# A two-block transformer kernel: expert weights in rows of 1024 columns, with gate and up of two column blocks in paired units

## The chip, the cores and the metric

One NeuronCore of a Trainium2 chip runs the whole program. The metric is the device time of one execution in microseconds; comparisons are made between medians of runs on one chip.

## The reference

Two blocks run one after the other on 256 tokens of width 1024 in fp32. The second layer of the first block ends in a mixture of eight experts, two for each token; that is where the change lies:

```python
def moe_swiglu(x, w_router, w_gate, w_up, w_down):
    ...
    for e in range(N_EXPERTS):
        h = jax.nn.silu(xf @ w_gate[e]) * (xf @ w_up[e])
        out = out + gates[:, e:e + 1].astype(xf.dtype) * (h @ w_down[e])
    return out.reshape(bsz, t, d)
```

`w_gate[e]` and `w_up[e]` are 1024 x 3584, `w_down[e]` is 3584 x 1024: 44 MB an expert, 352 MB in all. Before this stage come a gated delta net, a dense feed-forward and a windowed attention; after it comes the second block (sparse attention and a linear recurrence, twice).

## The kernel before

**Products in parts.** TensorE multiplies in a format shorter than fp32, so every weight is split in two: ScalarE casts a piece (128 x 1024 numbers) from the landing buffer `raw` to its high part (L2363), and VectorE subtracts that from the piece, which gives the low part (L3256). A product is then three matmuls (`mm3`, L1036 to L1038), or two (`mm2`, L1041 and L1042) where the tokens' own two parts lie side by side in one operand.

**Units.** An expert's 3584 columns are cut in seven blocks of 512. A unit is one expert and one block: gate (8 pieces' worth of 128 rows, as 4 pieces), up (4 pieces), and down (4 pieces). Each chosen expert has its tokens gathered ahead. Six experts are big (up to 128 tokens, `mm3`), two are small (numbers 5 and 6, up to 64 tokens, `mm2`; their two halves are added by a further matmul, `fold`, L2028, after ScalarE has copied the lower half, `bottom`, L2876). The list `UNITS` has 56 units; those of a small expert stand among those of big ones, at places written out by hand.

**The order of the work.** Each engine's program is written out by a loop over n, the number of the unit. TensorE does gate of unit n into PSUM bank 0, up of n into bank 1, turns (transposes) the result of unit n - 1, and does down of unit n - 2. ScalarE makes silu of bank 0 (L2872), VectorE multiplies that with bank 1 (`product`, L4030, which frees bank 1 and is signalled as `hh`), and both split the turned block (L2890, L4039). `claim(b)` makes TensorE wait until the last reader of a bank is done.

**The pieces.** SP loads chunks of two pieces (1 MB) into six slots of `raw`, in the order of use; a slot is free when both its pieces are split. There are nine slots for split pieces. In ScalarE's and VectorE's programs `after(x)` stands for the split of the piece that takes the slot of piece x, nine pieces ahead of TensorE; it waits until x is used. The queues run in order, so where `product` stands among these splits decides when it comes. For a big unit it stands before the split after the last piece of up. For a small unit it stands at the end, behind the four splits that follow its iteration's down:

```python
                if n > 1:
                    down(n - 2)
                if e in SMALLS:
                    product(n)
```

Chunks of gate and up hold 4 x 128 rows and 512 columns, so their rows in HBM are 2 KB long; a chunk of down has whole rows, in pairs, 8 KB.

Of the kernel before, what the change touches and what calls it, by code (L numbers as in the profile page):

```python
# [10 lines left out]
ACT = mybir.ActivationFunctionType  # L11
# [79 lines left out]
class Signals:  # L91
# [185 lines left out]
def _program(nc, ctx, p, out):  # L277
# [354 lines left out]
    COL = {s_: i_ for i_, s_ in enumerate(BIGS + SMALLS)}  # L632
    BEGINS = [0, 1, 5, 2, 3, 6, 4, 7]
    UNITS = [(s_, g_) for s_ in BIGS for g_ in range(7)]
    for s_, places in ((5, (10, 12, 15, 17, 20, 22, 25)), (6, (31, 33, 36, 38, 41, 43, 46))):
        for g_, n_ in enumerate(places):
            UNITS.insert(n_, (s_, g_))
    PREPARE = {}

    def prepare(s_, *places):  # L640
# [26 lines left out]
    def moe_table(W_):  # L667
# [17 lines left out]
    T_moe = moe_table(W)  # L685
    W.bar()
    moe_chunks = len(W.chunks)
    W2 = Weights(MORE_PIECES)
# [134 lines left out]
    def pool_program(gp):  # L823
# [117 lines left out]
        gp.wait_ge(*at("x_away", 0))  # L941
        out_before = None
        for n in range(NS + 1):
            for e, back_ in ((UNITS[n - 3][0], 3), (UNITS[n - 2][0], 2)):
                if n >= back_ and UNITS[n - back_][1] == 6 and e != 7 and (e in SMALLS) == (back_ == 3):
# [79 lines left out]
    def tensor_program(pe):  # L1025
# [946 lines left out]
        def main_experts():  # L1972
# [31 lines left out]
                k.then_inc(*up("p_picked", e))  # L2004
                busy[7] = [("pt", e), ("ids", e)]

            def gate_up(n, q):
                e, g = UNITS[n]
                a = TURN_OF[e]
                for i, x in enumerate(gu[n][4 * q:4 * q + 4]):  # L2010
                    _, w = piece_view(W, x)
                    if g == 0 and q == 0 and i % 2 == 0:
                        pe.wait_ge(*at("lo_g", e, i // 2))
                    pe.wait_ge(*at(lo_name(x), x))
                    if i == 0:
                        claim(q)
                    for j in range(2):
                        kk = 2 * i + j
                        if e in SMALLS:
                            k = mm2(bank[q][:, :], N4.xs[:, kk], sl(w, ALL, j), kk == 0, kk == 7)  # L2020
                        else:
                            k = mm3(bank[q][:, :], sl(N4.xg[a], ALL, kk), sl(w, ALL, j), kk == 0, kk == 7)
# [69 lines left out]

            gather_first(0)
            gather_first(1)
            for n in range(NS + 3):
                small = n < NS and UNITS[n][0] in SMALLS
                if n < NS:
                    gate_up(n, 0)
                if 3 <= n and UNITS[n - 3][1] == 6 and UNITS[n - 3][0] in SMALLS:
                    fold_y(UNITS[n - 3][0])  # L2100
# [4 lines left out]
                if n == NS + 2:  # L2105
# [245 lines left out]
    def scalar_program(a):  # L2351
# [492 lines left out]
        def main_experts():  # L2844
# [21 lines left out]
                a.copy(N4.gs[:, e:e + 1], bank[7][:, 256:257]).then_inc(*up("pt", e))  # L2866

            def silu(n):
                a.wait_ge(*(at("fold", n, 0) if UNITS[n][0] in SMALLS else at("used", gu[n][3])))
                if n > 1:  # L2870
                    a.wait_ge(*at("hh", n - 2))
                a.activation(N4.sg[:, n % 2, :], bank[0][:, :], ACT.Silu).then_inc(*up("sg", n))  # L2872

            def bottom(n, q):
                a.wait_ge(*at("used", gu[n][4 * q + 3]))
# [47 lines left out]
            gather(0, 0)  # L2923
            gather(0, 1)
            fits = None
            for n in range(NS + 1):
                small = n < NS and UNITS[n][0] in SMALLS
                if n == 8:
                    a.wait_ge(*at("flag"))
                    fits = a.value_load(B2.fits[0:1, :])  # L2930
                if n < NS:
                    for x in gu[n][0:3]:
                        after(x)
                    if small:
# [4 lines left out]
                if n < NS and not small:  # L2939
                    silu(n)  # L2940
                if 3 <= n and UNITS[n - 3][1] == 6 and UNITS[n - 3][0] in SMALLS:
                    a.wait_ge(*at("y_fold", UNITS[n - 3][0], 1))
                    y_out(UNITS[n - 3][0], 2, 64)
                for e, hf in prepared(n, "gather"):
                    gather(e, hf)
                if n < NS:
                    for x in gu[n][4:7]:
                        after(x)
                    if small:
                        bottom(n, 1)  # L2950
                    after(gu[n][7])
                if n > 2:
                    tick()
                if n:
                    turn(n - 1)
                for e, _ in prepared(n, "picked"):
                    picked(e)
                if small:
# [289 lines left out]
    def vector_program(v):  # L3248
# [744 lines left out]
        def main_experts():  # L3993
# [30 lines left out]

            def product(n):
                v.wait_ge(*at("sg", n))
                v.wait_ge(*(at("fold", n, 1) if UNITS[n][0] in SMALLS else at("used", gu[n][7])))
                if n > 1:
                    v.wait_ge(*at("h_turned", n - 2))
                v.tensor_tensor(N4.hh[:, n % 2, :], N4.sg[:, n % 2, :], bank[1][:, :], ALU.mult).then_inc(*up("hh", n))  # L4030

            def turn(n):
                v.wait_ge(*at("hi_h", n))
# [33 lines left out]
            route_ends()  # L4067
            ordering = order_steps()
            fits = None
            for n in range(NS + 1):  # L4070
                e, g = UNITS[n] if n < NS else (NE, 0)
                if n == 8:
                    v.wait_ge(*at("flag"))
                    fits = v.value_load(B2.fits[0:1, :])
                if n < NS:
                    for x in gu[n][0:4]:
                        after(x)
                if e == NE - 1 and g in (4, 5):
                    residual(g - 4)
                for s, hf in prepared(n, "gather"):  # L4080
                    gather(s, hf)
                if n == 1:
                    ids(0)
                for s, _ in prepared(n, "picks"):
                    picks(s)
                if n < NS:
                    for x in gu[n][4:6]:
                        after(x)
                    if n == 0:
                        product(n)  # L4090
                    after(gu[n][6])
                    if n and e not in SMALLS:
                        product(n)
                    after(gu[n][7])
                if n > 2:
                    tick()
                if n:
                    turn(n - 1)
                for s, _ in prepared(n, "picked"):
                    ids(s)  # L4100
                if n > 1:
                    down(n - 2)
                if e in SMALLS:
                    product(n)
                next(ordering, None)

            def last(between=None):
# [486 lines left out]
```

## Time and profile before

| | |
|---|---|
| median of 3 runs | 2117.64 us (2116.14 to 2118.65) |
| the profiled execution | 2114.0 us, of which the span is 2112.2 us |
| TensorE busy | 2052.2 us, 97% of the span |
| VectorE busy | 1737.3 us, 82% |
| ScalarE busy | 1502.0 us, 71% |
| GpSimd busy | 391.2 us, 19% |
| DMA | 564.04 MB, mean 267 GB/s |
| loads of expert weights | 3 x 112 chunks of 1 MB |

The page cuts the span in 40 slices of 52.8 us. Shares are averages over stages with different limits. The expert stage runs from about 480 to 1415 us. Matmuls are pipelined, and a row of the timeline gives each some 0.39 us while the next one starts 0.23 us later; so starts are subtracted here and not durations added. "<-" names what ended the idle time ahead of an instruction.

### The profile page before, as it was taken

How to read it: one execution, taken by the hardware profiler on the slowest of the kernel's cores; microseconds unless marked ns; L12 is line 12 of the kernel's file. 1: busy time of each engine (PE TensorE's matmuls, PEld its weight loads, DVE VectorE, ACT ScalarE, POOL GpSimd, SP SyncE). 2: the span in 40 equal slices, each digit the busy share in tenths (PEclk: the TensorE clock that was granted, in tenths of full speed). 3: DMA queues.
4: the chain of work that ended last, by engine and by line, in shares of the span. 5: the costliest groups of instructions: out<-in, count | busy, mean ns of one | idle time of the engine just before them, and what ended most of it. 6: DMA issues, size and time to landing. Idle time of an engine off the chain costs nothing.

```text
span 2112.2 us, 32754 instructions
## 1 busy us (share of the span) xinstructions
PE 2052.2 (97%) x12419; PEld 1771.1 (84%) x12419; DVE 1737.3 (82%) x2218; ACT 1502.0 (71%) x2051; POOL 391.2 (19%) x358
## 2 busy tenths in 40 slices
PE   9999999989999999999999999999999999999998
PEld 8888888868878777778787778879899888999887
DVE  6757766879999999999999999886699666689775
ACT  5644444567878888788888888776578845668964
POOL 1611000001001000000000000000658600367820
PEclk9999999999999999999999999999999999999999
DMA  8225955428999999999999999985656465655561
GB/s 290 91 72 156 282 188 179 163 92 319 382 351 390 397 398 391 397 397 386 399 398 389 397 398 395 390 310 170 196 180 190 149 229 180 191 173 182 168 218 57
DMA packets 282955, 564.04 MB, mean 267 GB/s; under 512 B 19600, under 2 KB 113576, under 8 KB 268456
## 3 DMA queue, kind: packets, MB, share of 16 engines
q1 hardware_dynamic: 270992, 527.60, 69.6%
q0 software_dynamic: 11696, 34.24, 5.7%
q8 instruction: 101, 1.65, 0.3%
q14 instruction: 62, 0.51, 0.1%
q10 hardware_dynamic: 104, 0.04, 0.0%
HBM read 548.32 MB, written 13.50 MB: 266 GB/s over the span
## 4 chain that ended last, share of the span: by engine, by line
PE 72%; DVE 12%; DMA 11%; ACT 3%; issue 1%; SPq 0%; ACTq 0%; DVEq 0%
PE bank L1036 18%; PE bank L1038 18%; PE bank L1037 18%; DMA raw<-in_moe_w_gate_dram 6%; DMA raw<-in_moe_w_up_dram 5%; DVE parts L3256 4%; PE bank L1638 4%; DVE fast L3256 3%; PE bank L1639 2%; PE bank L1046 2%; PE bank L2230 1%; PE bank L1041 1%; PE bank L1042 1%; PE bank L1217 1%; ACT parts L2363 1%
## 5 line engine op out<-in xcount | busy, mean ns | idle before, releaser
L3256 DVE TENSOR_TENSOR parts<-raw,parts 128x1024 fp32r<-128x1024 f32 x701 | 845.5, 1231 | 268.8 <-ACT parts L2363 264.0
L2363 ACT CAST parts<-raw 128x1024 fp32r<-128x1024 f32 x701 | 721.6, 1046 | 388.1 <-PE bank L1038 242.7
L3256 DVE TENSOR_TENSOR fast<-raw,fast 128x1024 fp32r<-128x1024 f32 x302 | 356.1, 1216 | 18.1 <-ACT fast L2363 15.2
L2363 ACT CAST fast<-raw 128x1024 fp32r<-128x1024 f32 x302 | 309.6, 1049 | 70.9 <-PE bank L1038 24.1
L1036 PE MATMUL bank<-parts,cols 128*128 128x512 f32 x740 | 297.5, 402 | 15.9 <-DVE parts L3256 8.1
L1036 PE MATMUL bank<-cols,parts 128*128 128x256 f32 x1040 | 300.9, 289 | 0.0
L1037 PE MATMUL bank<-cols,parts 128*128 128x256 f32 x1040 | 295.2, 284 | 0.0
L1038 PE MATMUL bank<-cols,parts 128*128 128x256 f32 x1040 | 295.0, 284 | 0.0
L1038 PE MATMUL bank<-parts,cols 128*128 128x512 f32 x740 | 290.9, 393 | 0.0
L1037 PE MATMUL bank<-parts,cols 128*128 128x512 f32 x740 | 290.2, 392 | 0.0
L1036 PEld LDWEIGHTS bank<-cols,parts 128*128 128x128 f32 x1040 | 199.6, 192 | 4.0 <-issue 2.6
L1037 PEld LDWEIGHTS bank<-cols,parts 128*128 128x128 f32 x1040 | 199.7, 192 | 0.6
L1038 PEld LDWEIGHTS bank<-cols,parts 128*128 128x128 f32 x1040 | 199.8, 192 | 0.0
L1036 PEld LDWEIGHTS bank<-parts,cols 128*128 128x128 f32 x740 | 140.1, 189 | 51.7 <-issue 16.9
L1038 PEld LDWEIGHTS bank<-parts,cols 128*128 128x128 f32 x740 | 139.9, 189 | 30.3
L1037 PEld LDWEIGHTS bank<-parts,cols 128*128 128x128 f32 x740 | 140.4, 190 | 27.4
L995 POOL TENSOR_SCALAR work<-work 88x255 f32<-88x255 f32 (+2 forms) x96 | 135.0, 1414 | 4.7
L1036 PE MATMUL bank<-parts,fast 128*128 128x512 f32 x318 | 125.9, 396 | 0.0
L1038 PE MATMUL bank<-parts,fast 128*128 128x512 f32 x318 | 124.2, 390 | 0.0
L1037 PE MATMUL bank<-parts,fast 128*128 128x512 f32 x318 | 124.0, 390 | 0.0
L1036 PE MATMUL bank<-fast,cols 128*128 128x512 f32 x284 | 112.2, 395 | 7.4 <-DVE parts L3256 6.2
L1638 PE MATMUL bank<-cols,parts 128*128 128x512 f32 x336 | 118.9, 399 | 0.0
(491 smaller groups left out, 3665.6 us busy)
## 6 DMA issues: line engine op xcount, KB each, us to landing
raw<-in_moe_w_gate_dram SPq DMA_DIRECT2D x112, 1024.0 KB, 12.0
raw<-in_moe_w_up_dram SPq DMA_DIRECT2D x112, 1024.0 KB, 11.6
raw<-in_moe_w_down_dram SPq DMA_DIRECT2D x112, 1024.0 KB, 11.8
raw<-in_w_in_dram SPq DMA_DIRECT2D x76, 1024.0 KB, 5.3
raw<-in_a_w_in_dram SPq DMA_DIRECT2D x11, 1024.0 KB, 11.4
raw<-in_ffn_w_gate_dram SPq DMA_DIRECT2D x11, 1024.0 KB, 5.5
raw<-in_ffn_w_up_dram SPq DMA_DIRECT2D x11, 1024.0 KB, 5.7
raw<-in_ffn_w_down_dram SPq DMA_DIRECT2D x11, 1024.0 KB, 5.0
```

The costliest lines, as they stand in the source:

```text
L995: k = gp.tensor_scalar(L2.AA[:, h + j, 0:T - s], L2.XS[:, h + j, 0:T - s], prm[:, c:c + 1], None, ALU.mult)
L1036: pe.matmul(o, l[0], r[0], start=start, stop=False)
L1037: pe.matmul(o, l[0], r[1], start=False, stop=False)
L1038: return pe.matmul(o, l[1], r[0], start=False, stop=stop)
L1041: pe.matmul(o, both, r[0], start=start, stop=False)
L1042: return pe.matmul(o, both, r[1], start=False, stop=stop)
L1046: return pe.transpose(o, i, ident[0:n, 0:n])
L1217: k = pe.matmul(o[rs, 64 * j:64 * j + 64], l[rs, j, :], r[rs, j, :], start=True, stop=True)
L1638: pe.matmul(bank[b][:, :], w[0][:, k], XT_both[:, k, :], start=k == 0, stop=False, skip_group_check=True)
L1639: k_ = pe.matmul(bank[b][:, 0:T], w[1][:, k], XT[0][:, k], start=False, stop=k == 7, skip_group_check=True)
L2363: a.copy(dst[0], src).then_inc(*up(o + "hi", x))
L3256: v.tensor_tensor(dst[1], src, dst[0].bitcast(F32), ALU.subtract).then_inc(*up(o + "lo", x))
```

## The change

Two neighbouring units of one expert make a pair, "a" and "b"; the seventh block of an expert stays alone ("one"). In a pair, unit a holds the gate of both column blocks and unit b the up of both, in chunks of 2 x 128 rows and 1024 columns, so that rows in HBM are 4 KB long. Each piece is used in both halves: j = 0 goes to bank 0, j = 1 to bank 1. The silus of both are made in unit a, the products of both in unit b. The transposes of a unit come two units later instead of one, its down three instead of two. The places of the small experts' units are moved so that pairs stay together: the units of expert 5 stand at 11, 12, 16, 17, 20, 21 and 24 instead of 10, 12, 15, 17, 20, 22 and 25; those of expert 6 at 32, 33, 37, 38, 41, 42 and 45. The number of chunks, pieces, matmuls and splits stays.

```diff
-    for s_, places in ((5, (10, 12, 15, 17, 20, 22, 25)), (6, (31, 33, 36, 38, 41, 43, 46))):
+    for s_, places in ((5, (11, 12, 16, 17, 20, 21, 24)), (6, (32, 33, 37, 38, 41, 42, 45))):
...
+    KIND = ["one" if g_ == 6 else "ab"[g_ % 2] for s_, g_ in UNITS]
...
+    def unit_pieces(n):
+        e, g = UNITS[n]
+        if KIND[n] != "one":
+            mine = []
+            for k0 in range(0, 8, 2):
+                src = chosen_rows(W, "moe_w_gate" if KIND[n] == "a" else "moe_w_up", e, lambda w, k=k0, c=1024 * (g // 2): rows_of(w, k, k + 2)[:, :, c:c + 1024])
+                mine += W.chunk((2, 1024), [(whole, src)], [one(i) for i in range(2)])
+            return mine
...
+            if n == NS + 1:
+                last = down_pieces(W, NS - 1)
+            if n >= 3:
+                dn.append(last if n == NS + 2 else down_pieces(W, n - 3))
...
                     for j in range(2):
-                        kk = 2 * i + j
+                        if KIND[n] == "one":
+                            q, kk, wj = i // 4, 2 * (i % 4) + j, sl(w, ALL, j)
+                            first = i % 4 == 0 and j == 0
+                        else:
+                            q, kk, wj = j, i, sl(w, ALL, 0, slice(512 * j, 512 * j + 512))
+                            first = i == 0
+                        if first:
+                            claim(q)
...
-                busy[q] = ("sg", n) if q == 0 else ("hh", n)
+                if KIND[n] == "one":
+                    busy[part] = ("hh", n) if part else ("sg", n)
+                elif part:
+                    busy[0], busy[1] = (("sg", n), ("sg", n + 1)) if KIND[n] == "a" else (("hh", n - 1), ("hh", n))
...
-                if 1 <= n <= NS:
-                    turn(n - 1)
+                if 2 <= n <= NS + 1:
+                    turn(n - 2)
...
-                    if j in (1, 3):
-                        fold(n, j // 2)
-                if 2 <= n <= NS + 1:
-                    down(n - 2, folds if small else None)
+                    if j in (1, 2):
+                        fold(n, j - 1)
+                if 3 <= n <= NS + 2:
+                    down(n - 3, folds if small else None)
...
-                if n > 1:
-                    down(n - 2)
+                if n < NS and KIND[n] == "a":
+                    silu(n)
+                    silu(n + 1)
+                if n > 2:
+                    down(n - 3)
...
+            def products_of(n):
+                if KIND[n] == "b":
+                    product(n - 1)
+                if KIND[n] != "a":
+                    product(n)
...
-                if n > 1:
-                    down(n - 2)
+                if n > 2:
+                    down(n - 3)
                 if e in SMALLS:
-                    product(n)
+                    products_of(n)
```

VectorE's queue at the first small unit, expert 5, block 0, as it stood before. L3256 is a split, L4039 the split of a turned block, L4030 a product; the last is the small unit's, and the row after it belongs to the next unit's gate.

```order
L3256 TENSOR_TENSOR fast<-raw,fast 128x1024 [waits s_hi] x4
L3256 TENSOR_TENSOR parts<-raw,parts 128x1024 [waits s_hi] x5
L3256 TENSOR_TENSOR fast<-raw,fast 128x1024 [waits s_hi] x3
L4039 TENSOR_TENSOR fast<-bank6,fast 128x512 [waits s_act_expert]
L3256 TENSOR_TENSOR fast<-raw,fast 128x1024 [waits s_hi]
L3256 TENSOR_TENSOR parts<-raw,parts 128x1024 [waits s_hi] x3
L4030 TENSOR_TENSOR work<-work,bank1 128x512 [waits s_pe_expert,s_act_expert]
L3256 TENSOR_TENSOR parts<-raw,parts 128x1024 [waits s_hi] x2
```

The same queue now, from the turned block of the first small unit of the pair (blocks 0 and 1 of expert 5) to the next big unit. L3305, L4095 and L4080 are the lines that were L3256, L4039 and L4030.

```order
L4095 TENSOR_TENSOR fast<-bank6,fast 128x512 [waits s_act_expert]
L3305 TENSOR_TENSOR parts<-raw,parts 128x1024 [waits s_hi] x4
L3305 TENSOR_TENSOR fast<-raw,fast 128x1024 [waits s_hi] x4
L3305 TENSOR_TENSOR parts<-raw,parts 128x1024 [waits s_hi] x4
L4095 TENSOR_TENSOR fast<-bank6,fast 128x512 [waits s_act_expert]
L3305 TENSOR_TENSOR parts<-raw,parts 128x1024 [waits s_hi]
L3305 TENSOR_TENSOR fast<-raw,fast 128x1024 [waits s_hi] x3
L4080 TENSOR_TENSOR work<-work,bank0 128x512 [waits s_pe_expert,s_act_expert]
L4080 TENSOR_TENSOR work<-work,bank1 128x512 [waits s_pe_expert,s_act_expert]
L3305 TENSOR_TENSOR fast<-raw,fast 128x1024 [waits s_hi]
```

One product behind a small unit's last four splits has become two, of both banks, behind the four splits of a pair's second unit; none stands between the two units of the pair.

TensorE's queue at the end of the same small unit before: the last matmuls of down (bank 5), the fold of bank 1, and the first of the next unit's gate. `s_act_expert` is ScalarE's signal (silu), `s_lo` VectorE's (a piece is split); `s_dve_expert`, which comes further down with the first matmul of up, is VectorE's product.

```order
L1036 MATMUL bank5<-fast 128x512
L1037 MATMUL bank5<-fast 128x512
L1038 MATMUL bank5<-fast 128x512
L2028 MATMUL bank1<-fast 128x512 [waits s_act_expert]
L1036 MATMUL bank0<-fast,cols 128x512 [waits s_act_expert,s_lo]
L1037 MATMUL bank0<-fast,cols 128x512
L1038 MATMUL bank0<-fast,cols 128x512
```

And now, at the end of the pair's second unit, down, and then the first piece of the next pair's gate:

```order
L1065 MATMUL bank5<-fast 128x512
L1066 MATMUL bank5<-fast 128x512
L1067 MATMUL bank5<-fast 128x512
L1065 MATMUL bank0<-fast,cols 128x512 [waits s_dve_expert,s_lo]
L1066 MATMUL bank0<-fast,cols 128x512
L1067 MATMUL bank0<-fast,cols 128x512
L1065 MATMUL bank1<-fast,cols 128x512 [waits s_dve_expert]
L1066 MATMUL bank1<-fast,cols 128x512
L1067 MATMUL bank1<-fast,cols 128x512
```

The wait for the product has moved from the first matmul of up to the first matmul of gate, four pieces earlier, and stands on both banks.

## Rows read from the trace of the kernel before

**Rows 1.** The page: TensorE's busy time, and VectorE and DMA in 40 slices.
```profile
PE 2052.2 (97%) x12419; PEld 1771.1 (84%) x12419; DVE 1737.3 (82%) x2218; ACT 1502.0 (71%) x2051; POOL 391.2 (19%) x358
...
DVE  6757766879999999999999999886699666689775
...
DMA  8225955428999999999999999985656465655561
```

**Rows 2.** Windows of the expert stage: busy time, granted clock, DMA share, rate.
```profile
core 0: us, PE busy (x) PEld busy (x) DVE busy (x) ACT busy (x) POOL busy (x), PEclk, DMA share, GB/s
500.00:652.00 152.00, 146.15 (x660) 120.78 (x660) 147.74 (x197) 119.66 (x136) 10.31 (x4) 0.98 0.99 368
...
1286.00:1400.00 114.00, 114.00 (x517) 94.84 (x516) 104.49 (x100) 92.04 (x102) 3.78 (x3) 1.00 1.04 393
652.00:1286.00 634.00, 609.06 (x2730) 499.44 (x2729) 595.85 (x579) 532.21 (x602) 15.46 (x10) 0.99 1.04 396
```

**Rows 3.** TensorE's waits, 652 to 1286 us: total us, times, longest.
```profile
PE bank L1036 <- DVE parts L3256: 13.6, 8, 1.9
PE bank L2028 <- ACT fast L2876: 4.9, 5, 1.5
PE bank L1036 <- DVE fast L3256: 3.8, 3, 1.8
PE bank L1036 <- DVE work L4030: 2.5, 5, 0.5
```

**Rows 4.** ScalarE's waits in the same stretch.
```profile
ACT parts L2363 <- DMA raw<-in_moe_w_up_dram: 18.4, 25, 3.3
...
ACT fast L2363 <- DMA raw<-in_moe_w_up_dram: 5.8, 10, 0.9
```

**Rows 5.** TensorE's timeline at unit (5,0): start us, us, instruction.
```profile
646.17 0.63 PE L1046 MATMUL bank<-work 128*128 128x128 f32 x4
...
652.11 0.39 PE L1041 MATMUL bank<-parts,fast 128*128 128x512 f32 x1
...
662.59 0.39 PE L2028 MATMUL bank<-fast 128*128 128x512 f32 x1
...
665.77 0.39 PE L1036 MATMUL bank<-fast,cols 128*128 128x512 f32 x1
```

**Rows 6.** Windows at falls of the clock; columns as in rows 2.
```profile
588.40:592.20 3.80, 0.01 (x1) 0.03 (x1) 3.80 (x5) 2.14 (x4) 0.00 (x0) 0.80 1.06 401
592.20:597.50 5.30, 5.30 (x15) 4.33 (x16) 5.30 (x6) 1.20 (x2) 0.00 (x0) 0.50 0.99 366
826.22:829.63 3.41, 3.41 (x10) 2.63 (x9) 3.41 (x3) 3.19 (x4) 0.00 (x0) 0.50 1.00 410
```

**Rows 7.** DMA in 1271.5 to 1277.5 us, and in 1385 to 1393 us.
```profile
DMA packets 1170, 2.33 MB, mean 388 GB/s; under 512 B 35, under 2 KB 35, under 8 KB 1169
...
DMA packets 466, 3.38 MB, mean 422 GB/s; under 512 B 54, under 2 KB 54, under 8 KB 54
```

**Rows 8.** VectorE's timeline at unit (5,0), and one product at 781 us.
```profile
647.28 0.68 DVE L4030 TENSOR_TENSOR work<-work,bank 128x512 f32<-128x512 f32 x1
...
668.00 1.22 DVE L3256 TENSOR_TENSOR fast<-raw,fast 128x1024 fp32r<-128x1024 f32 x1
669.14 0.68 DVE L4030 TENSOR_TENSOR work<-work,bank 128x512 f32<-128x512 f32 x1
669.74 2.35 DVE L3256 TENSOR_TENSOR fast<-raw,fast 128x1024 fp32r<-128x1024 f32 x2
...
780.92 0.68 DVE L4030 TENSOR_TENSOR work<-work,bank 128x512 f32<-128x512 f32 x1
```

**Rows 9.** TensorE's timeline at 781 us, with the idle time and its releaser.
```profile
781.75 0.47 PE L1036 MATMUL bank<-parts,cols 128*128 128x512 f32 x1 [0.49 <-DVE work L4030]
```

**Rows 10.** ScalarE's timeline at unit (5,0): the silu.
```profile
663.02 0.60 ACT L2872 ACTIVATE work<-bank 128x512 f32<-128x512 f32 x1
```

More of the change, by code:

```diff
@@ L634, in _program @@
     UNITS = [(s_, g_) for s_ in BIGS for g_ in range(7)]
-    for s_, places in ((5, (10, 12, 15, 17, 20, 22, 25)), (6, (31, 33, 36, 38, 41, 43, 46))):
+    for s_, places in ((5, (11, 12, 16, 17, 20, 21, 24)), (6, (32, 33, 37, 38, 41, 42, 45))):
         for g_, n_ in enumerate(places):
             UNITS.insert(n_, (s_, g_))
+    KIND = ["one" if g_ == 6 else "ab"[g_ % 2] for s_, g_ in UNITS]
+    assert all(UNITS[n_ + 1] == (s_, g_ + 1) for n_, (s_, g_) in enumerate(UNITS) if KIND[n_] == "a")
     PREPARE = {}
@@ L684, in moe_table, with main_table @@
         return gu, dn
-    T_moe = moe_table(W)
+    def unit_pieces(n):
[6 more added lines that the diff above has]
+            return mine
+        mine = []
+        for name in ("moe_w_gate", "moe_w_up"):
+            for kh in range(2):
+                src = chosen_rows(W, name, e, lambda w, k=4 * kh, c=512 * g: rows_of(w, k, k + 4)[:, :, c:c + 512])
+                mine += W.chunk((4, 512), [(whole, src)], [two(i) for i in range(2)])
+        return mine
+    def main_table():
+        gu, dn = [], []
+        for n in range(NS + 3):
+            if n < NS:
+                gu.append(unit_pieces(n))
+                W.used(*gu[-1])
+            if n == NS + 1:
+                last = down_pieces(W, NS - 1)
+            if n >= 3:
+                dn.append(last if n == NS + 2 else down_pieces(W, n - 3))
+                W.used(*dn[-1])
+        return gu, dn
+    T_moe = main_table()
     W.bar()
@@ L943, in pool_program @@
         for n in range(NS + 1):
-            for e, back_ in ((UNITS[n - 3][0], 3), (UNITS[n - 2][0], 2)):
-                if n >= back_ and UNITS[n - back_][1] == 6 and e != 7 and (e in SMALLS) == (back_ == 3):
+            for e, back_ in ((UNITS[n - 4][0], 4), (UNITS[n - 3][0], 3)):
+                if n >= back_ and UNITS[n - back_][1] == 6 and e != 7 and (e in SMALLS) == (back_ == 4):
                     rows_out(e, out_before)
@@ L2094, in main_experts @@
             gather_first(1)
-            for n in range(NS + 3):
+            for n in range(NS + 4):
                 small = n < NS and UNITS[n][0] in SMALLS
@@ L2104, in main_experts @@
                     picked(0)
-                if n == NS + 2:
+                if n == NS + 3:
                     scatter_last(NE - 1)
@@ L2925, in main_experts @@
             fits = None
-            for n in range(NS + 1):
+            for n in range(NS + 2):
                 small = n < NS and UNITS[n][0] in SMALLS
@@ L2933, in main_experts @@
                         after(x)
-                    if small:
+                    if small and KIND[n] == "one":
                         bottom(n, 0)
@@ L2938, in main_experts @@
                     picked(0)
-                if n < NS and not small:
+                if n < NS and not small and KIND[n] == "one":
                     silu(n)
-                if 3 <= n and UNITS[n - 3][1] == 6 and UNITS[n - 3][0] in SMALLS:
-                    a.wait_ge(*at("y_fold", UNITS[n - 3][0], 1))
-                    y_out(UNITS[n - 3][0], 2, 64)
+                if 4 <= n < NS and UNITS[n - 4][1] == 6 and UNITS[n - 4][0] in SMALLS:
+                    a.wait_ge(*at("y_fold", UNITS[n - 4][0], 1))
+                    y_out(UNITS[n - 4][0], 2, 64)
                 for e, hf in prepared(n, "gather"):
@@ L2949, in main_experts @@
                     if small:
+                        if KIND[n] != "one":
+                            bottom(n, 0)
                         bottom(n, 1)
@@ L2953, in main_experts @@
                     tick()
-                if n:
-                    turn(n - 1)
+                if n > 1:
+                    turn(n - 2)
                 for e, _ in prepared(n, "picked"):
                     picked(e)
-                if small:
+                if small and KIND[n] == "one":
                     silu(n)
-                if n > 1:
-                    down(n - 2)
+                if n < NS and KIND[n] == "a":
[3 more added lines that the diff above has]
+                    down(n - 3)
             return fits, lambda between=None: down(NS - 1, between)
@@ L4069, in main_experts @@
             fits = None
-            for n in range(NS + 1):
+            for n in range(NS + 2):
                 e, g = UNITS[n] if n < NS else (NE, 0)
@@ L4086, in main_experts @@
                 if n < NS:
-                    for x in gu[n][4:6]:
+                    for x in gu[n][4:7]:
                         after(x)
-                    if n == 0:
-                        product(n)
-                    after(gu[n][6])
-                    if n and e not in SMALLS:
-                        product(n)
+                    if e not in SMALLS:
+                        products_of(n)
                     after(gu[n][7])
@@ L4096, in main_experts @@
                     tick()
-                if n:
-                    turn(n - 1)
+                if n > 1:
+                    turn(n - 2)
                 for s, _ in prepared(n, "picked"):
                     ids(s)
-                if n > 1:
-                    down(n - 2)
+                if n > 2:
+                    down(n - 3)
                 if e in SMALLS:
-                    product(n)
+                    products_of(n)
                 next(ordering, None)
```

36 lines of the change are left out of this document (21 added, 15 removed).

## The prediction

> **What bounds the kernel now.** I read the page first: TensorE is busy 97% of the span, and from slice 9 to slice 24 the DMA row and the VectorE row stand at 9 too [rows 1]. That is the expert stage, the only place the change touches, so everything below is read there. The windows split it [rows 2]. From 652 to 1286 us, where the units of the two small experts stand among those of the big ones, the sixteen DMA engines are busy without a break (share 1.04, 396 GB/s) and TensorE is idle 634.0 - 609.1 = 24.9 us. From 1286 to 1400 us, big units alone, TensorE is never idle. The waits of TensorE between 652 and 1286 us add to 13.6 + 4.9 + 3.8 + 2.5 = 24.8 us [rows 3]; behind them stand ScalarE's casts, which wait for the chunks (six kinds of such waits, 18.4 us the largest, 5.8 the smallest, 78.4 in all [rows 4]). So with small units among the big ones the stream of weights sets the pace: 6 chunks of 1.049 MB a unit at 396 GB/s are 15.9 us. TensorE needs 16.9 for a big unit (transposes and the 24 matmuls of down 652.11 - 646.17 = 5.9 us [rows 5], and 48 matmuls at the same 0.23) and, with 48 matmuls in all, some 12 for a small one.
>
> What faster chunks can give is therefore bounded by TensorE's own idle time there, 24.8 us, and by the clock that it cost: four times in this stretch the granted clock falls to 0.50 (1.2 GHz) for 3.4 us after TensorE had waited [rows 6], at most 1.7 us each.
>
> **Part 1, rows of 1024 columns: what the transfers gain.** A stretch in which nearly all packets are 2 KB moves 388 GB/s; one of 8 KB packets, the down chunks, moves 422 [rows 7]. Per engine that is 16 x 2048 / 388 = 84.5 ns and 16 x 8192 / 422 = 310.6 ns a packet; on the line between them a 4 KB packet takes 159.8 ns, 410 GB/s. Before, a unit has 4.19 MB at 388 and 2.10 at 422: 15.77 us. After, six of seven column blocks have their gate and up in 4 KB packets: 3.60 MB at 410, 0.60 at 388, 2.10 at 422: 15.28 us. So 0.49 us a unit, for the 40 units that 634 us hold 19.6 us, if DMA sets the pace everywhere. Bounds: nothing, if 4 KB goes like 2 KB; 0.74 us a unit (30 us), if it goes like 8 KB. Either way it can only take TensorE's 24.8 us of waits.
>
> **Part 2, both banks claimed at once: what it adds.** This is the step that I think decides. Before, gate fills bank 0 and up fills bank 1, so the multiplication silu x up, which frees bank 1, has the next unit's gate (four pieces, 5.5 us) to finish in. After, the gates of a pair claim bank 0 and bank 1 with their first piece, and so they wait for the products of the unit before. After a big unit this costs nothing: the product starts at 647.28 [rows 8], 1.1 us after TensorE has gone on from up to the transposes [rows 5], a second one adds 0.6, and TensorE has transposes and down in between, 5.9 us.
>
> After a small unit it is different, since VectorE's products stand behind the four splits of that unit's down in its queue (the order shows it). The trace has the very case, unit (5,0), the first of expert 5, where DMA is not late. TensorE starts its gate at 652.11 and the next unit's gate at 665.77, 13.66 us later [rows 5]. VectorE starts the product at 669.14 and ends it at 669.82 [rows 8]. Five times in the stretch the product came even later than the four pieces covered: 0.5 us each [rows 3], one of them at 781.75, 0.15 us after a product that began at 780.92 and took 0.68 [rows 8, 9]. Under the new claim TensorE would have stood from 665.77 until 669.97: 4.2 us for one small unit.
>
> For a pair of small units it is longer. VectorE needs for a unit 12 splits at 1.14 (start to start, 668.00 to 669.14), 0.6 for the product (669.14 to 669.74 [rows 8]) and as much for the split of the turned block, of the same shape: 14.9 us, against TensorE's 13.66, so the second unit adds 1.2. ScalarE adds something: in (5,0) its silu stood at 663.02, right behind the fold of bank 0 at 662.59 [rows 5, 10], and four casts followed; now a second silu (0.60) waits for a fold that is one down piece (1.4) later, with those four casts and VectorE behind it. Between 0 and 2.0 us of that comes through; I take 0.9. A pair: 4.2 + 1.2 + 0.9 = 6.3 us.
>
> The list of units gives eight such places: four pairs (units 11 and 12, 16 and 17, 32 and 33, 37 and 38) at 6.3; two pairs (20 and 21, 41 and 42) one of whose downs is a small unit's, 16 matmuls for 24, so that TensorE arrives 1.8 earlier, at 8.1; and the two last small units (24 and 45), lone and with such a down, at 4.2 + 1.8 = 6.0. Together 25.2 + 16.2 + 12.0 = 53.4 us. Bounds: 8 x 4.2 = 33.6, if the pairs cost no more than the single case in the trace, and 61, with all of the 2.0.
>
> The Trainium skill, "Perfetto Trace Analysis", section Matmuls under "Optimizing Tensor Performance", says that independent matmul groups should rotate through different PSUM banks so that the evacuation of one overlaps the next group's matmuls. The trace agrees: as long as the next group has another bank, the late product costs 0.5 us [rows 3].
>
> **Part 3, the clock.** After the one long wait in the stage, 3.8 us before 592.20, the clock stays at 0.50 for 5.3 us of work [rows 6], a loss of 2.65. A hold of six takes more of such a dip within itself; I take 1.5 for each of eight, bounds 0 and 2.65, and give back the four dips of before: 12 - 6.8 = +5 us.
>
> **Edits with no cost that I can see.** Turn and down a unit later: TensorE's, VectorE's and ScalarE's instructions keep their number; the end of the stage has three downs left instead of two, where TensorE is busy anyway [rows 2]; at its start VectorE sets the pace (147.7 of 152 us [rows 2]) and has its work in the same number. If that cover were gone it would be one turn, 0.4 us, and one down, 5.5, once. SP issues the same 336 chunks, four of one matrix in a row. GpSimd's adding of an expert's rows comes a unit later, in a queue that is busy 15 of 634 us.
>
> **The sum.** Waits that go, -24.8; holds that come, +53.4; clock, +5: +34 us. The profiled execution is 2114.0 us, 3.6 below the median of the runs, 2117.64; the added time is put on the median: 2151 us, slower by 1.6%. After it the stage is no longer bound by DMA: 634 us become some 667, and the stream falls to about 376 GB/s.
>
> **Rivals.** (1) *DMA still sets the pace and the holds are only waits that it would have had anyway.* For it: DMA is at 1.04 all through [rows 2], and a TensorE that is held finds nine split pieces ready. Against it: VectorE is busy 595.9 of 634 us [rows 2], so it cannot catch up after a hold either, and the case of (5,0) has no wait for DMA before its last split. It gives 19.6 us: 2098, faster by 0.9%. A stretch with fewer than 2.5 us of hold at each place (24.8 less 5 for what remains, over eight) decides for it. The Trainium skill, "DMA: Bandwidth & Descriptors", section "iDMA fabric", gives 408.7 GB/s for a core's load stream from SP in 1 MiB DMAs with 4 KiB rows; by that figure a unit would gain 0.46 us in place of 0.49, an estimate. (2) *Holds at the low bound, no further cost of the clock*: 33.6 - 24.8 - 6.8 = +2 us, 2120, no difference that can be told. (3) *The old waits stay in part beside the holds*, since ScalarE still copies the small units' lower halves ahead of the folds, and the clock costs its 2.65: 53.4 - 12.4 + 21.2 - 6.8 = +55, 2173.
>
> **How the numbers follow.** A measurement of this kernel can tell about 0.2% (4.2 us) from no change. My forecast and rival 3 are slower: 0.62 and 0.18. Rival 2 has 0.08. Rival 1 has 0.12: it needs the claim of the second bank to be harmless, against the case in the trace. The range reaches from 2113, which takes in rival 2, to 2178, past rival 3; about 0.12 is left out below and 0.05 above. Faster 0.12, same 0.08, slower 0.80.
>
> **What would show it.** In the profile of the changed kernel: TensorE's waits for VectorE's product (one line, was 2.5 us) at about eight places, 4 to 8 us each and 40 to 60 in all, each before the first gate matmul after small units; the waits for split pieces nearly gone; in the small stretch a DMA share below 1 and less than 390 GB/s, with half as many 2 KB packets or fewer; eight or so falls of the clock in place of four; big units at 16 to 17 us as before. The forecast is wrong if these waits sum to under 25 us, or if the stream rises above 405 GB/s.

## The result and the profile after

The changed kernel takes 2160.18 us (median of 4 runs, 2158.22 to 2165.67); the kernel before took 2117.15 beside it (4 runs, 2116.14 to 2118.65). The ratio is 1.0207, with a 95% interval of 1.0186 to 1.0227: slower by 43.0 us. The forecast was 2151, with a range of 2113 to 2178.

The profiled execution of the changed kernel is the slowest of its four, 2165.67 us, 5.5 above the median. It has a wait of TensorE for GpSimd behind the expert stage, in a line that the change doesn't touch, which the profile of the kernel before doesn't have. Of the experiments below only number 6 shows it, again in the slowest of its runs, so it is kept out of the ledger. TensorE's waits from 1458 us on begin with it (us in total, times, longest):

```profile
PE bank L2269 <- POOL work L1028: 5.6, 1, 5.6
```

The page, to be held against [rows 1]:

```profile
PE 2063.9 (95%) x12419; PEld 1780.8 (82%) x12419; DVE 1747.2 (81%) x2218; ACT 1509.4 (70%) x2051; POOL 390.3 (18%) x358
...
DVE  6757766879999888899898889986699676689765
...
DMA packets 233803, 564.04 MB, mean 261 GB/s; under 512 B 19600, under 2 KB 113576, under 8 KB 219304
```

All engines execute as many instructions as before. VectorE's row, all nines in the stage before, has eights now: it stands at times. TensorE is busy 2063.9 us instead of 2052.2 with the same 12,419 matmuls, so some of them went slower. The packets fell from 282,955 to 233,803, by 49,152: every two of 98,304 packets of 2 KB became one of 4 KB, six of seven column blocks, as the change says.

Windows of the stage, in the columns of [rows 2]:

```profile
652.00:1286.00 634.00, 582.86 (x2567) 478.75 (x2566) 567.45 (x549) 507.71 (x573) 17.22 (x11) 0.95 0.99 378
1318.00:1400.00 82.00, 82.00 (x371) 68.14 (x371) 76.60 (x72) 68.72 (x75) 3.84 (x3) 1.00 1.01 379
```

Where small units stand among the big ones, TensorE is now idle 634.0 - 582.9 = 51.1 us, before 24.9; the stream has fallen from 396 to 378 GB/s, though its packets are longer. With big units alone TensorE is never idle, as before. What it waits for in the first window (total us, times, longest), against [rows 3]:

```profile
PE bank L1065 <- DVE work L4080: 47.6, 8, 6.4
PE bank L2067 <- ACT fast L2920: 3.4, 4, 1.7
PE bank L1070 <- DVE fast L3305: 0.2, 1, 0.2
```

L4080 is `product`, L1065 the first matmul of `mm3`, L2067 `fold`, L2920 `bottom`, L3305 VectorE's split, L2402 ScalarE's cast, L2916 silu. The waits for split pieces, 17.4 us before, are 0.2. ScalarE's waits for chunks, 78.4 us in [rows 4], are nearly gone as well:

```profile
ACT parts L2402 <- DMA raw<-in_moe_w_gate_dram: 1.4, 3, 0.6
...
ACT fast L2402 <- DMA raw<-in_moe_w_up_dram: 0.7, 2, 0.5
ACT fast L2402 <- DMA raw<-in_moe_w_gate_dram: 0.5, 2, 0.3
```

So the stream no longer binds. In its place stand eight holds by one VectorE instruction. The first of them, after units 11 and 12, in VectorE's timeline and then TensorE's (start us, us; the bracket is the idle time and its releaser):

```profile
698.58 0.69 DVE L4095 TENSOR_TENSOR fast<-bank,fast 128x512 fp32r<-128x512 f32 x1
699.18 1.22 DVE L3305 TENSOR_TENSOR parts<-raw,parts 128x1024 fp32r<-128x1024 f32 x1
700.31 3.50 DVE L3305 TENSOR_TENSOR fast<-raw,fast 128x1024 fp32r<-128x1024 f32 x3
703.72 1.29 DVE L4080 TENSOR_TENSOR work<-work,bank 128x512 f32<-128x512 f32 x2
```

```profile
704.55 0.76 PE L1065 MATMUL bank<-fast,cols 128*128 128x512 f32 x1 [6.00 <-DVE work L4080]
705.12 0.63 PE L1066 MATMUL bank<-fast,cols 128*128 128x512 f32 x1
705.54 0.63 PE L1067 MATMUL bank<-fast,cols 128*128 128x512 f32 x1
```

VectorE makes the split of the turned block, then four splits of pieces that TensorE doesn't need yet, then the two products, and 0.15 us after the first product's end TensorE goes on. It had stood 6.00 us, and its matmuls then start 0.43 us apart instead of 0.23: the clock has fallen. The other seven holds are alike: the longest after the lone unit 24, the shortest after the pair 41 and 42:

```profile
910.51 0.80 PE L1065 MATMUL bank<-fast,cols 128*128 128x512 f32 x1 [6.45 <-DVE work L4080]
```

```profile
1214.86 0.76 PE L1065 MATMUL bank<-fast,cols 128*128 128x512 f32 x1 [5.27 <-DVE work L4080]
```

Each hold has a fall of the clock with it, and the start of the stage has one more. Windows laid on these nine falls, of which the first two, the longest and the sum are shown (second number: TensorE's busy time; the third from the end is the granted clock):

```profile
500.40:503.81 3.41, 3.41 (x8) 2.71 (x9) 3.24 (x8) 0.82 (x2) 0.00 (x0) 0.51 1.03 410
701.70:708.53 6.83, 3.98 (x10) 3.13 (x10) 3.30 (x4) 1.04 (x1) 0.00 (x0) 0.50 1.03 409
...
1264.90:1275.14 10.24, 6.02 (x14) 4.76 (x15) 6.09 (x7) 2.67 (x3) 0.00 (x0) 0.50 1.01 388
sum 61.45, PE 42.03 PEld 33.37 DVE 32.14 ACT 11.55 POOL 0.00; mean PE 4.67 PEld 3.71 DVE 3.57 ACT 1.28 POOL 0.00
```

TensorE worked 42.0 us at 1.2 GHz. At half the pace that is 21.0 lost, where before it was (4 x 3.41 + 5.30) / 2 = 9.5 [rows 6]. Both are upper estimates, as the starts are 0.43 us apart for 0.23, less than twice as far.

At the stage's start (480 to 652 us) TensorE's waits were 3.8 + 1.4 + 0.7 = 5.9 us before. After:

```profile
PE bank L1065 <- ACT work L2916: 7.5, 3, 4.4
PE bank L2032 <- DVE cols L4072: 2.2, 1, 2.2
PE bank L1065 <- DVE work L4080: 1.7, 1, 1.7
```

These are 11.4 us. The longest, 4.42 us ahead of 500.34, is that of unit 1 (the up of the first pair, counted from 0) for the two silus of units 0 and 1. ScalarE's timeline shows how they came to be late:

```profile
497.25 1.04 ACT L2402 CAST fast<-raw 128x1024 fp32r<-128x1024 f32 x1 [1.58 <-DMA raw<-in_moe_w_gate_dram]
498.31 1.28 ACT L2916 ACT_TABLE_LOAD   x1
499.60 1.09 ACT L2916 ACTIVATE work<-bank 128x512 f32<-128x512 f32 x2
```

They stand behind eight casts, the last of which waits for a chunk of the next pair, and need a table load first. Before, the first silu stood behind four casts and began at 490.60 us, with the same table load, while TensorE had the other bank to go on with.

**The ledger.** Waits in the small stretch 51.2 - 24.8 = +26.4 us, at the start 11.4 - 5.9 = +5.5. What the clock cost is seen best in TensorE's busy time over the whole stage, from the first gate matmul to the matmuls that spread the last expert's rows over the tokens; first before, then after:

```profile
482.48:1415.66 933.18, 901.74 (x4052) 741.78 (x4050) 875.56 (x911) 766.68 (x863) 35.94 (x30) 0.99 1.03 389
```

```profile
484.76:1458.33 973.57, 910.29 (x4052) 749.65 (x4050) 883.34 (x911) 774.41 (x863) 30.63 (x30) 0.97 0.98 373
```

The same 4,052 matmuls take 910.3 - 901.7 = +8.6 us, less than the 21.0 - 9.5 = 11.5 of the upper estimates. Together +40.5, and the stage is 973.6 - 933.2 = 40.4 us longer. The medians differ by 43.0; the two profiled executions differ by 51.7, of which 2.3 lie ahead of the stage and 9.0 behind it.

### The profile page after: what moved, and what is told of

The parts are those of the page before. It is cut to its first block, busy times and chain, and to the rows that moved or that the text cites. A ratio compares the mean times of both kernels' runs of the same rounds, so it can differ in the third digit from the quotient of the medians.

```text
span 2163.9 us, 32722 instructions
## 1 busy us (share of the span) xinstructions
PE 2063.9 (95%) x12419; PEld 1780.8 (82%) x12419; DVE 1747.2 (81%) x2218; ACT 1509.4 (70%) x2051; POOL 390.3 (18%) x358
## 2 busy tenths in 40 slices
DMA packets 233803, 564.04 MB, mean 261 GB/s; under 512 B 19600, under 2 KB 113576, under 8 KB 219304
## 4 chain that ended last, share of the span: by engine, by line
PE 71%; DVE 14%; POOL 6%; issue 3%; DMA 3%; ACT 2%; SPq 1%; DVEq 0%; ACTq 0%; POOLq 0%
PE bank L1065 19%; PE bank L1067 18%; PE bank L1066 18%; DVE parts L3305 6%; DVE fast L3305 4%; PE bank L1667 4%; POOL work L1024 3%; PE bank L1075 2%; PE bank L1668 2%; POOL work L1028 2%; PE bank L1246 1%; DMA work<-in_w_ig_dram 1%; PE bank L1070 1%; PE bank L1071 1%; POOL work L1019 1%
## 5 line engine op out<-in xcount | busy, mean ns | idle before, releaser
L3305 DVE TENSOR_TENSOR parts<-raw,parts 128x1024 fp32r<-128x1024 f32 x701 | 848.8, 1234 | 274.9 <-ACT parts L2402 261.4
L2402 ACT CAST parts<-raw 128x1024 fp32r<-128x1024 f32 x701 | 724.2, 1047 | 379.4 <-PE bank L1067 297.5
L3305 DVE TENSOR_TENSOR fast<-raw,fast 128x1024 fp32r<-128x1024 f32 x302 | 358.2, 1220 | 53.1 <-ACT fast L2402 43.1
L2402 ACT CAST fast<-raw 128x1024 fp32r<-128x1024 f32 x302 | 310.6, 1050 | 112.7 <-PE bank L1067 109.0
L1065 PE MATMUL bank<-cols,parts 128*128 128x256 f32 x1040 | 300.5, 289 | 0.0
L1065 PE MATMUL bank<-parts,cols 128*128 128x512 f32 x718 | 289.4, 403 | 2.7 <-ACT work L2916 1.4
L1066 PE MATMUL bank<-parts,cols 128*128 128x512 f32 x718 | 282.9, 394 | 0.0
L1067 PE MATMUL bank<-parts,cols 128*128 128x512 f32 x718 | 282.8, 394 | 0.0
L1065 PEld LDWEIGHTS bank<-cols,parts 128*128 128x128 f32 x1040 | 199.3, 192 | 4.0 <-issue 2.0
L1065 PE MATMUL bank<-fast,cols 128*128 128x512 f32 x306 | 126.8, 414 | 55.5 <-DVE work L4080 49.3
L1065 PEld LDWEIGHTS bank<-parts,cols 128*128 128x128 f32 x718 | 137.5, 191 | 34.4 <-issue 4.7
L1067 PEld LDWEIGHTS bank<-parts,cols 128*128 128x128 f32 x718 | 136.8, 190 | 29.6
L1066 PEld LDWEIGHTS bank<-parts,cols 128*128 128x128 f32 x718 | 137.3, 191 | 27.8
L1065 PE MATMUL bank<-parts,fast 128*128 128x512 f32 x344 | 136.5, 397 | 0.0
L1067 PE MATMUL bank<-parts,fast 128*128 128x512 f32 x344 | 134.2, 390 | 0.0
L1066 PE MATMUL bank<-parts,fast 128*128 128x512 f32 x344 | 133.9, 389 | 0.0
L1067 PE MATMUL bank<-fast,cols 128*128 128x512 f32 x306 | 124.2, 406 | 0.0
```

The costliest lines, as they stand in the source:

```text
L1065: pe.matmul(o, l[0], r[0], start=start, stop=False)
L1066: pe.matmul(o, l[0], r[1], start=False, stop=False)
L1067: return pe.matmul(o, l[1], r[0], start=False, stop=stop)
L2402: a.copy(dst[0], src).then_inc(*up(o + "hi", x))
L3305: v.tensor_tensor(dst[1], src, dst[0].bitcast(F32), ALU.subtract).then_inc(*up(o + "lo", x))
```

## The experiments

The theory: the holds come from the place of the products in VectorE's queue, behind four splits, now that both banks are claimed with a pair's first piece; longer rows would have given some 20 us by themselves. The rivals: longer rows give nothing or do harm; the new places of the small units cost the time; the holds as such are cheap and the clock costs it.

**1. The new order with rows of 2 KB.** Each 1 MB chunk of the changed kernel is filled from as many bytes in rows of 512 columns, so that wrong weights are multiplied.

```diff
-                src = chosen_rows(W, ..., e, lambda w, k=k0, c=1024 * (g // 2): rows_of(w, k, k + 2)[:, :, c:c + 1024])
-                mine += W.chunk((2, 1024), [(whole, src)], [one(i) for i in range(2)])
+                src = chosen_rows(W, ..., e, lambda w, k=4 * (k0 // 4), c=1024 * (g // 2) + 256 * (k0 % 4): rows_of(w, k, k + 4)[:, :, c:c + 512])
+                mine += W.chunk((2, 1024), [(narrow, src)], [one(i) for i in range(2)])
```

> The changed kernel's order with transfers of 2 KB rows as before (each chunk of gate and up takes 4 x 128 rows of 512 columns into the same place, so wrong weights are multiplied; all else is kept). Theory of the holds: the order alone costs the time, and its stage needs only 376 GB/s, which 2 KB rows give (396): 2160 us, the same as the changed kernel within 5, with eight waits for the product of 5 to 6.5 us. Rival, that the 4 KB rows cost it: 2117 to 2125 us.

Measured: 2157.88 us (2155.95 to 2160.79), 1.019 of before (1.0173 to 1.0207). TensorE's waits from 652 to 1286 us, and then the window:

```profile
PE bank L1069 <- DVE work L4084: 43.6, 8, 6.5
PE bank L2071 <- ACT fast L2924: 6.8, 6, 1.8
```

```profile
652.00:1286.00 634.00, 583.61 (x2562) 479.48 (x2561) 567.03 (x549) 507.64 (x571) 17.23 (x11) 0.95 1.01 377
```

The same eight holds and the same stream as with 4 KB rows. In the new order the length of the rows is worth nothing that can be told, and the loss is all there without it.

**2. The old order with rows of 4 KB.** The kernel before, with six of seven blocks' gate and up chunks filled from rows of 1024 columns; here too wrong weights are multiplied.

```diff
+                        if W_ is W and g < 6:
+                            src = chosen_rows(W_, name, e, lambda w, k=4 * (g % 2) + 2 * kh, c=1024 * (g // 2): rows_of(w, k, k + 2)[:, :, c:c + 1024])
+                            mine += W_.chunk((4, 512), [(wide, src)], [two(i) for i in range(2)])
+                            continue
```

> The order of before with transfers of 4 KB rows (chunks of gate and up of blocks 0 to 5 take 2 x 128 rows of 1024 columns into the same place, so wrong weights are multiplied). Theory: DMA sets the pace of the order of before among the small units, 410 GB/s in place of 388 for these packets give up to 19.6 us, less what TensorE's other waits keep: 2098 to 2108 us, the waits for split pieces (17.4 us) down to a third. Rival, that 4 KB packets go no faster: 2117 us, 396 GB/s as before.

Measured: 2096.08 us (2093.62 to 2097.49), 0.9897 (0.988 to 0.9913): 20.7 us faster than before, and 2 us under the range expected.

```profile
PE bank L1044 <- DVE parts L3264: 8.0, 8, 1.8
PE bank L1044 <- DVE work L4038: 4.3, 8, 0.9
PE bank L1044 <- DVE fast L3264: 1.4, 1, 1.4
PE bank L2036 <- ACT fast L2884: 0.8, 1, 0.8
```

```profile
652.00:1286.00 634.00, 619.39 (x2812) 510.11 (x2811) 609.82 (x596) 549.67 (x621) 17.09 (x11) 1.00 1.03 407
```

The stream rose from 396 to 407 GB/s, the waits fell from 24.8 to 14.5, and the granted clock is 1.00. The rows are worth what their packets promised, where the order lets TensorE take it. The stage, 933.2 us before, takes 914.7: of the 18.5 us, 10.6 are waits of TensorE and 7.9 its busy time (893.9 for 901.7), as the clock falls less often.

**3. Products ahead of the four splits.** The changed kernel with two statements exchanged in VectorE's loop.

```diff
-                if n > 2:
-                    down(n - 3)
                 if e in SMALLS:
                     products_of(n)
+                if n > 2:
+                    down(n - 3)
```

> The changed kernel, but in a small unit's iteration VectorE makes the products ahead of the four splits that follow down, not behind them. Theory of the holds: each of the eight waits loses four splits of 1.14 us, 4.6 us, so 47.6 us become 11 to 15 and most falls of the clock go: 2160 - 36 - 8 = 2116 us, 2108 to 2124. Rival (the wait is for something else than the place of the product, such as ScalarE's copies of the lower halves): 2150 us or more.

Measured: 2110.62 us (6 runs, 2106.29 to 2111.36), 0.9964 (0.9952 to 0.9977): 49.6 us less than the changed kernel, and faster than before. The place of the first hold in VectorE's timeline and TensorE's:

```profile
699.76 0.68 DVE L4095 TENSOR_TENSOR fast<-bank,fast 128x512 fp32r<-128x512 f32 x1
700.37 1.27 DVE L4080 TENSOR_TENSOR work<-work,bank 128x512 f32<-128x512 f32 x2
701.56 1.22 DVE L3305 TENSOR_TENSOR parts<-raw,parts 128x1024 fp32r<-128x1024 f32 x1
```

```profile
701.19 0.47 PE L1065 MATMUL bank<-fast,cols 128*128 128x512 f32 x1 [1.46 <-DVE work L4080]
```

The hold is 1.46 us for 6.00: the 4.54 that went are the four splits (703.72 - 699.18 = 4.54). The matmuls behind it run at full clock. Over the window the eight waits for the product add to 7.7 us, and TensorE now waits about as long (8.2 us, six times) for `bottom`. The same VectorE work in another place in the queue makes the difference.

**4. The new places alone.** The kernel before, with the small units at the changed kernel's places.

```diff
-    for s_, places in ((5, (10, 12, 15, 17, 20, 22, 25)), (6, (31, 33, 36, 38, 41, 43, 46))):
+    for s_, places in ((5, (11, 12, 16, 17, 20, 21, 24)), (6, (32, 33, 37, 38, 41, 42, 45))):
```

> The kernel before, but with the small units at the places of the change, two of them next to each other; no pairs, 2 KB rows, turns one unit later as before. Theory of the holds: the claim of both banks is the cause, not the places; here up alone waits for the product, and the gate of a small unit covers 3.6 us of it: 2117 to 2126 us. Rival, that small units side by side starve TensorE by themselves: 2140 us or more.

Measured: 2120.46 us (10 runs, 2116.98 to 2122.51), 1.0013 (1.0004 to 1.0023). The new places, with two small units in a row, cost 3.7 us in the old order. They are not the cause of the 43.

**5. The holds filled with work.** 22 further matmuls into a bank that nobody reads then, ahead of each of the eight claims; the products stay where they are.

```diff
+                if 0 < n < NS and UNITS[n - 1][0] in SMALLS and KIND[n - 1] != "a":
+                    claim(6)
+                    for _ in range(22):
+                        pe.matmul(bank[6][:, :], N4.fold_m, N4.fold_in[0], start=True, stop=True)
```

> The changed kernel with 22 extra matmuls (5.0 us, their result is never read) on TensorE after each of the eight small places, ahead of the wait for the product. Theory: the end of each wait is set by VectorE, so it comes no later; what goes is the fall of the clock that follows (19 us of the 21 us of work lost at 1.2 GHz in the stage of the changed kernel): 2142 us, 2138 to 2150, with one or two falls in the stage in place of nine, and eight waits of about 1 us. Rival (the slow matmuls after a wait are hidden, since VectorE or DMA would hold TensorE up there anyway): 2156 to 2162 us.

Measured: 2143.8 us (2138.99 to 2145.66), 1.013 (1.0115 to 1.0145): 16.4 us less than the changed kernel, with 8 x 22 x 0.23 = 40 us more work for TensorE. The window:

```profile
652.00:1286.00 634.00, 622.63 (x2822) 512.65 (x2821) 583.51 (x566) 520.98 (x586) 17.23 (x11) 1.00 1.01 387
```

The granted clock is 1.00 for 0.95. The added work gives the kernel nothing but the clock, so the falls behind the holds cost the changed kernel some 16 us. The busy time in the stage agrees: it is 932.9 us, without the 39.9 of the added matmuls 893.0, which is 17.3 under the changed kernel's 910.3.

**6. Products behind two of the four splits.**

```diff
-                if n > 2:
-                    down(n - 3)
                 if e in SMALLS:
-                    products_of(n)
+                    for i, x in enumerate(dn[n - 3]):
+                        if i == 2:
+                            products_of(n)
+                        after(x)
+                elif n > 2:
+                    down(n - 3)
```

> The changed kernel with the small units' products behind two of the four splits. Theory: the wait follows the place in VectorE's queue, 1.14 us a split: eight waits of 3.4 to 4 us (30 us in all), falls of the clock shorter: 2132 to 2142 us, in the middle between 2160 and 2111. Rival (something else ends the waits, and the gain of products first came from another place): near one of the two ends.

Measured: 2137.43 us (2135.47 to 2145.79), 1.0094 (1.0079 to 1.0108). The waits for the product, from 652 to 1286 us:

```profile
PE bank L1065 <- DVE work L4080: 27.5, 8, 4.2
```

47.6, 27.5 and 7.7 us with four, two and no splits ahead: 20 for each two splits, eight times 2.3 being 18. The time follows, 2160, 2137, 2111. The clock's part doesn't: TensorE's busy time in the stage is 910.3, 912.5 and 897.0 us in the profiled executions. There holds of 2.9 to 4.2 us cost as much in slow matmuls as those of 5.3 to 6.5, though the falls were expected to be shorter.

**7. The first expert's units single.** Experiment 3, with the units of expert 0 in the old order of gate and up, one bank each.

```diff
-    KIND = ["one" if g_ == 6 else "ab"[g_ % 2] for s_, g_ in UNITS]
+    KIND = ["one" if g_ == 6 or s_ == 0 else "ab"[g_ % 2] for s_, g_ in UNITS]
```

> Products first as in e3, and the first expert's seven units all single (gate and then up of one block, 2 KB rows), so that the four waits at the start of the stage, 9 us in e3, where no down stands between gate and up, fall back to the 2 us of before. Theory: TensorE bounds the stage there, so these come off one for one, and 1.7 us of the clock: 2101 to 2104 us. Rival (VectorE sets the pace at the start, as the prediction had it, and the waits are covered): 2109 to 2112 us.

Measured: 2105.4 us (5 runs, 2103.51 to 2109.16), 0.995 (0.9937 to 0.9963), a little above what was expected. TensorE's waits from 480 to 652 us:

```profile
PE bank L2032 <- DVE cols L4072: 3.8, 1, 3.8
PE bank L1065 <- DVE work L4080: 2.4, 3, 1.0
PE bank L1065 <- DVE parts L3305: 0.7, 1, 0.7
```

The waits for silu, 7.3 us in experiment 3, are gone; 1.6 of them came back in the wait of L2032, which is at its 3.8 of before. The start's waits were 11.2 and are 6.9; the medians differ by 5.2, with some runs of the two overlapping, and the profiled stages by 6.4 (927.4 and 921.0). With experiment 8, which can't be told from it, this is the best version that computes the reference: 11.5 us under the kernel before, 55 under the changed one.

**8. Folds one piece later.** Experiment 7, with both folds one piece further into a down that is a small unit's, where TensorE still waited for `bottom`.

```diff
-                    if j in (1, 2):
-                        fold(n, j - 1)
+                    first = 2 if UNITS[n - 3][0] in SMALLS else 1
+                    if j in (first, first + 1):
+                        fold(n, j - first)
```

> As e7, and the folds of a small unit whose iteration has a small unit's down stand one piece later, so that ScalarE's copies of the lower halves (8.2 us of waits in e3) are ready. Theory: 2 to 4 us less than e7, 2098 to 2101. Rival (the later fold delays silu and product by as much): the same as e7 within 2 us or slower.

Measured: 2106.11 us (6 runs, 2100.53 to 2114.07), 0.9954 (0.9937 to 0.9972): no difference from experiment 7, and my expectation missed. The waits from 652 to 1286 us:

```profile
PE bank L1065 <- DVE work L4081: 7.3, 8, 1.5
PE bank L2067 <- ACT fast L2921: 4.6, 5, 1.7
PE bank L1065 <- DVE parts L3306: 3.8, 2, 2.5
PE bank L1070 <- DVE parts L3306: 2.2, 2, 1.1
```

The folds wait 4.6 us for 7.1, but the split pieces 6.0 for 3.1, and the product 7.3 for 6.4: what one wait gave, the others took. That DMA stands behind these was not separated further.

## Why the prediction held, and where it didn't

The time lies 9 us above the forecast, within the range. Step by step:

- **What bounds the kernel: right.** The stream set the pace between 652 and 1286 us; experiment 2 changes the transfers alone and the time falls.
- **Part 1, the rows: right.** 0.49 us a unit, 19.6 us in all, was the estimate; experiment 2 gave 20.7, in part as waits and in part through the clock. From 690 to 694 us the changed kernel moves hardly anything but 4 KB packets, at 411 GB/s, where the line between 2 and 8 KB gave 410:

```profile
DMA packets 428, 1.64 MB, mean 411 GB/s; under 512 B 27, under 2 KB 27, under 8 KB 428
```

  The Trainium skill, "DMA: Bandwidth & Descriptors", section "iDMA fabric", has 408.7 GB/s for a core's load stream with such rows; this row agrees within 0.6%. "Waits that go, -24.8" was a little large: 3.6 us remained, at the folds (3.4) and a split piece.
- **Part 2, the holds: right in mechanism and places, a little large in size.** Eight holds were predicted, 53.4 us; there are eight, 47.6. The four full pairs took 6.00, 5.70, 5.62 and 6.01 where 6.3 stood, the lone units 6.45 and 6.27 where 6.0 stood. The two pairs with a small unit's down took 6.26 and 5.27 where 8.1 stood: of the 1.8 us that TensorE was to arrive earlier it spent 1.21 and 1.69 waiting at the fold of the pair's second unit. So 2.9 of the 3.6 us of waits that stayed came off these two holds.
- **Part 3, the clock: under-sized.** I took 1.5 us for each hold and +5 in all. The eight falls hold 42.03 - 3.41 = 38.6 us of work, at most 19.3 lost or 2.4 each; experiment 5 gives 16.4 in the medians and 17.3 in busy time, some 2 each, and the stage's busy time +8.6 against before. My argument, that a hold of six takes more of a fall within itself, failed, since the falls grow too: the four of before last 3.41 us each, as the one in [rows 6] at 826.22, whereas those with the holds last up to 10.24.
- **"Edits with no cost that I can see": wrong for the stage's start.** I held VectorE to be the bound there, with its work in the same number. What came late was ScalarE's silu: in a pair both silus stand behind eight casts, up to one for the next pair, while TensorE, with no turn or down yet to do, has only unit 1, whose first piece claims both banks. The waits rose by 5.5 us. Experiment 7 takes this apart and gets 5.2 us back. The step asked which engine is busy in the stretch; it should have asked which banks the first matmul of unit 1 waits for.
- **The sum.** +34 against 43.0: clock +3.6, start +5.5, waits that stayed +3.6, less 5.8 of holds too many, is 6.9 of the 9. That makes the 40.4 by which the profiled stage grew; the other 2 us no term accounts for. The number came as near as it did partly by luck: holds taken too large made up for a start taken at nothing.
- **Rival 1 (2098): the holds are only waits that would have come anyway.** It fell, since VectorE doesn't catch up; yet its number is nearly that of experiment 2, where there are no holds. **Rival 2 (2120)** fell with holds of 6 instead of 4.2. **Rival 3 (2173)** had both too large, the clock's loss (21.2 us for the holds) and the waits that remain (12.4).
- **The signs looked for:** eight waits of 5.27 to 6.45 us, 47.6 in sum; 0.2 for split pieces; 0.99 and 378 GB/s; one seventh of the 2 KB packets; eight falls: all as said. So the expected gain was not lost to contention. The holds gave the stream so much time that TensorE had nothing left to win from it, which is why experiment 1 and the changed kernel take the same.

Experiment 3 also bears on the rule of the Trainium skill named ahead ("Perfetto Trace Analysis", section Matmuls under "Optimizing Tensor Performance"). With the same banks claimed at the same point, the wait is 1.46 us for 6.00: here the evacuation's place in its queue decided how long the claim of the two banks waited.

## What to carry to other kernels

When an edit makes a matmul claim a bank earlier, look at what stands ahead of the instruction that frees the bank in its engine's queue, and move that instruction forward in the same edit: two statements exchanged were worth 49.6 us here. A gain in the transfers counts only while TensorE waits for transfers, so test it by itself in the old order. Price a repeated stop of TensorE with the slow matmuls behind it: here they were some 2 us on 6, and no less where the stop was 3.4 us (27.5 / 8, experiment 6).

## What the hardware showed that I had not expected

- A hold of 5.27 to 6.45 us brought a fall of the granted clock to 0.50 that lasted up to 10.24 us, TensorE working 2.8 to 6.0 us in it. With holds of 2.9 to 4.2 us (experiment 6) the window's clock was 0.97, yet TensorE's busy time in the stage was as long (912.5 and 910.3 us); with waits up to 1.7 us (experiment 3) the clock was 1.00.
- 40 us of useless matmuls put into the holds made the kernel 16.4 us faster (experiment 5).
- From 701.70 to 708.53 us, the fall that begins within the first hold, the stream went on at 409 GB/s, while ScalarE was busy 1.0 us and VectorE 3.3 us of these 6.8: chunks kept landing that were not split. The stream fell only behind that, to 299 GB/s from 708.53 to 715.36 us, when TensorE was busy at full clock again: here the engines that feed TensorE stood before the stream did.
